# Clearing products left out of a mixture-of-experts prologue, affinities turned between two token halves, and a 24-column tile spread over five tiles

**Trace summary.** How to read it: one execution, slowest core, us unless ns; L and a number is a source line. 1 busy time by engine, 2 the same in 40 slices (tenths; PEclk the granted TensorE clock), 3 DMA queues, 4 the chain that set the end, 5 groups by cost and what they waited for, 6 DMA issues and landing times. The chain is left out here.

```text
span 2928.4 us, 34044 instructions
## 1 busy us (share of the span) xinstructions
PE 2696.2 (92%) x14735; PEld 2080.1 (71%) x14735; DVE 518.5 (18%) x1129; ACT 361.9 (12%) x826; POOL 70.9 (2%) x87
## 2 busy tenths in 40 slices
PE   7998788788887888999998999999999998999999
PEld 5674444344444445888886888888888886888888
DVE  1421001000100001111214411111111223411111
ACT  2320101010101011000113201000000112201000
POOL 0000000000000000000100000000000100000000
PEclk9987878877877788999998999999999998999999
DMA  9567999999999999445551243445345552244440
GB/s 360 204 250 304 428 428 429 428 428 429 428 428 429 428 428 398 142 160 168 149 184 61 84 158 130 146 156 172 130 155 159 153 168 87 87 144 144 130 158 28
DMA packets 251101, 694.29 MB, mean 237 GB/s; under 512 B 12944, under 2 KB 194560, under 8 KB 225920
## 3 DMA queue, kind: packets, MB, share of 16 engines
q1 hardware_dynamic: 248544, 688.54, 62.7%
q10 hardware_dynamic: 2464, 4.39, 0.4%
HBM read 691.85 MB, written 1.05 MB: 237 GB/s over the span
## 5 line engine op out<-in xcount | busy, mean ns | idle before, releaser
L1135 PE MATMUL banks<-ZT,ring 128*128 128x256 f32 x2816 | 624.2, 380 | 0.0
L1135 PEld LDWEIGHTS banks<-ZT,ring 128*128 128x128 f32 x2816 | 535.9, 190 | 73.5 <-issue 0.5
L1035 PE MATMUL banks<-ring,BK 128*32 128x512 f32 x2048 | 275.8, 681 | 124.0 <-DMA ring<-in_w 108.7
L1151 PE MATMUL banks<-ZP,ring 128*128 128x256 f32 x1408 | 316.9, 379 | 0.0
L1151 PEld LDWEIGHTS banks<-ZP,ring 128*128 128x128 f32 x1408 | 267.5, 190 | 36.4
L1035 PEld LDWEIGHTS banks<-ring,BK 128*32 128x32 f32 x2048 | 64.8, 118 | 319.8 <-DMA ring<-in_w 148.1
L1348 PE MATMUL banks<-ZT,ring 128*128 128x256 f32 x1024 | 239.0, 388 | 0.0
L1348 PEld LDWEIGHTS banks<-ZT,ring 128*128 128x128 f32 x1024 | 197.8, 195 | 28.1 <-issue 0.4
L2107 DVE TENSOR_TENSOR ZP<-banks,RB 128x512 f32<-128x512 f32 x88 | 60.8, 691 | 686.9 <-PE banks L1135 686.7
L1064 PE MATMUL banks<-ring,GB 128*32 128x512 f32 x976 | 154.0, 776 | 0.0
L1645 ACT ACTIVATE ZP<-ZP 128x256 f32<-128x256 f32 x88 | 36.6, 416 | 838.2 <-DVE ZP L2107 838.2
(11 more groups left out here) (349 smaller groups left out, 2043.6 us busy)
## 6 DMA issues: line engine op xcount, KB each, us to landing
ring<-in_w SPq DMA_DIRECT2D x189, 2048.0 KB, 20.2
ring<-in_w_in SPq DMA_DIRECT2D x79, 1024.0 KB, 5.3
ring<-in_ffn_w_gate SPq DMA_DIRECT2D x44, 1024.0 KB, 5.4
ring<-in_ffn_w_up SPq DMA_DIRECT2D x44, 1024.0 KB, 7.9
ring<-in_ffn_w_down SPq DMA_DIRECT2D x44, 1024.0 KB, 4.9
ring<-in_w_mod SPq DMA_DIRECT2D x24, 1024.0 KB, 11.5
ring<-in_w_branch SPq DMA_DIRECT2D x16, 1024.0 KB, 5.9
ring<-in_w_out SPq DMA_DIRECT2D x12, 1024.0 KB, 5.0
```

Source lines behind the costliest of these rows:

```text
L1035: last = mm(ps[32 * j:32 * j + 32, 4 + b, :], XE[:, k, :], slot(n)[:, 512 * b:512 * b + 512], start=(k < 4), stop=(k >= 4))
L1135: last = mm(ps[:, 4 + q % 4, 256 * w:256 * w + 256], slot(n + w)[:, 256 * k + P * (q % 2):256 * k + P * (q % 2) + P], ZT[:, k, :], start=( ...
L1151: last = mm(ps[:, c // 2, 256 * (c % 2):256 * (c % 2) + 256], slot(n + 2)[:, D * (q % 2) + P * c:D * (q % 2) + P * c + P], FH[:, q % 4, :] ...
```

**Timings so far.**

- time, median of 3 runs: 2923.59 us (2923.55 to 2929.06)
- the profiled execution's own time, and its span: 2930.21 us, 2928.4 us
- TensorE busy over the span: 92%
- mean granted clock of TensorE over the span: 0.917
- granted clock, DMA share and GB/s, 200 to 228 us (top-k, first gather): 0.66, 0.73, 300
- the same, 228 to 240 us (first expert's first products): 0.80, 0.61, 239
- the same, 240 to 330 us (experts): 0.79, 0.91, 385
- the same, 1412 to 1461 us (layer 0, token tiles 7 to 10 among them): 1.00, 0.60, 150; TensorE busy 49.00 of 49 us
- HBM rate in most of the experts' part: 428 GB/s

**Reference program.**

```python
def expert_choice_ffn(h, w_router, w1, w3, w2):
    aff = jax.nn.softmax((h @ w_router).astype(jnp.float32), axis=-1)
    gate, idx = lax.top_k(jnp.swapaxes(aff, 1, 2), cap)          # cap = 32
    xe = jax.vmap(lambda hb, ib: hb[ib])(h, idx)
    hid = jax.nn.silu(jnp.einsum('becd,edf->becf', xe, w1)) * jnp.einsum('becd,edf->becf', xe, w3)
    ye = jnp.einsum('becf,efd->becd', hid, w2) * gate[..., None].astype(h.dtype)
    ...                                                          # scatter-add of ye

for l in range(DEPTH_2):                                         # 2 layers
    x = x + 0.5 * swiglu(...)
    u = rms_norm(x, mix_norm[l])
    (a_q, a_k, a_v, b_x, b_b, b_c,
     c_q, c_kc, c_vc, c_ks, c_vs, c_kw, c_vw, c_g,               # c_g: 24 gate columns
     d_q, d_k, d_v, d_g, gate_logits) = jnp.split(u @ w_in[l], SPLIT_POINTS, axis=-1)
    ...
```

**Change tried.** Three things. The four products with zeros go, with the buffer of zeros that they read; the first expert's scatter products begin their banks themselves (`start` set in the first half of each bank). The tokens are turned in two halves of 8 transposes: first half, affinities, second half; ScalarE waits for each half by itself, and the turning of the vectors' columns and one early load of the down weights (aside 5) come after the second half. In the layers, the 24 gate columns are laid beside the 1,024 columns of the retention, and the 1,048 are multiplied as five tiles, four of 210 columns and one of 208, in place of four of 256 and one of 24. The sigmoid of the gates becomes an instruction of its own on the data copied out, and the rotation of the retention's heads waits for one more tile.

```diff
-PB_AQ, ..., PB_VW, PB_DQ, PB_DV, PB_G = (
-    0, 512, 640, 768, 1280, 1408, 1536, 1664, 1792, 2304, 2816)
+PB_AQ, ..., PB_VW, PB_G, PB_DQ, PB_DV = (
+    0, 512, 640, 768, 1280, 1408, 1536, 1664, 1792, 1816, 2328)
+TOK_AT = [256 * m for m in range(7)] + [PB_G + 210 * m for m in range(5)] + [PB_W]
+TOK_W = [TOK_AT[m + 1] - TOK_AT[m] for m in range(12)]
...
-            sp.wait_ge(tokens_full, 1)
+            sp.wait_ge(tokens_full, 2)
             sp.wait_ge(unit_done, U_ROUTER + 1)
             load_aside(5)
...
+                for m in range(7, 12):
+                    c0 = C_G + TOK_AT[m] - PB_G
+                    cols(L_TOK + m, w_in2, c0, c0 + TOK_W[m])
...
-            for c in range(KC):
-                for t in range(TT):
+            def turn_tokens(t):
+                for c in range(KC):
                     last = tr(ps[:, 2 * t + c // 4, P * (c % 4):P * (c % 4) + P], RZ[:, c, P * t:P * t + P], ident)
-            last.then_inc(tokens_full, 1)
-            pe.wait_ge(v2_in, 16 * V2_LOADS)
-            tr(ps[:, 7, 0:V2_N], vrow[0:V2_N, :], ident[0:V2_N, 0:V2_N]).then_inc(cols_turned, 1)
+                last.then_inc(tokens_full, 1)
+            turn_tokens(0)
             pe.wait_ge(aff_ready, 1)
             for t in range(TT):
                 last = tr(ps[0:NE, 5, P * t:P * t + P], AFF[:, t, :], ident)
             last.then_inc(afft_full, 1)
-            pe.wait_ge(zeros_set, 1)
+            turn_tokens(1)
+            pe.wait_ge(v2_in, 16 * V2_LOADS)
+            tr(ps[:, 7, 0:V2_N], vrow[0:V2_N, :], ident[0:V2_N, 0:V2_N]).then_inc(cols_turned, 1)
             pe.wait_ge(tokens_out, 4)
-            for b in range(4):
-                mm(ps[:, b, :], ident, zeros, start=True, stop=False, skip_group_check=True)
...
-                              start=False, stop=last_one, skip_group_check=True)
+                              start=(first and c % 2 == 0), stop=last_one, skip_group_check=True)
...
-                    elif m < 11:
+                    elif m < 12:
...
-                        last = tok_tile(ZT, n, 4 + m % 4, 256)
-                    elif m == 11:
-                        last = tok_tile(ZT, n, 4 + m % 4, 24)
+                        last = tok_tile(ZT, n, 4 + m % 4, TOK_W[m])
...
-            act.wait_ge(tokens_full, 1)
             for t in range(TT):
+                act.wait_ge(tokens_full, t + 1)
...
-                tile(11, PB[:, :, PB_G:PB_G + 24], ACT.Sigmoid, n=24)
+                wait_tile(act, 7, TILE_BY, na, nv)
+                fn(PB[:, :, PB_G:PB_G + 24], PB[:, :, PB_G:PB_G + 24], ACT.Sigmoid)
+                tile(11, PB[:, :, TOK_AT[11]:TOK_AT[12]], n=TOK_W[11])
...
                 wait_tile(dve, 8, TILE_BY, na, nv)
+                wait_tile(dve, 9, TILE_BY, na, nv)
...
-            nc.gpsimd.memset(zeros, 0.0).then_inc(zeros_set, 1)
```

More of the change, by code:

```diff
@@ L61 @@
 C_A, C_BX, C_CQ, C_KC, C_KS, C_G, C_DQ, C_DV, C_DG, C_GATES = 0, 768, 2304, 2816, 3072, 3584, 3608, 4120, 4632, 5144
-PB_AQ, PB_AK, PB_AV, PB_CQ, PB_KS, PB_VS, PB_KW, PB_VW, PB_DQ, PB_DV, PB_G = (
-    0, 512, 640, 768, 1280, 1408, 1536, 1664, 1792, 2304, 2816)
-PB_W = PB_G + 24
+PB_AQ, PB_AK, PB_AV, PB_CQ, PB_KS, PB_VS, PB_KW, PB_VW, PB_G, PB_DQ, PB_DV = (
+    0, 512, 640, 768, 1280, 1408, 1536, 1664, 1792, 1816, 2328)
+PB_W = PB_DV + 512
+TOK_AT = [256 * m for m in range(7)] + [PB_G + 210 * m for m in range(5)] + [PB_W]
+TOK_W = [TOK_AT[m + 1] - TOK_AT[m] for m in range(12)]
 NORMED = 1664
@@ L241, in build @@
         aside_in = sem("aside_in")
-        zeros_set = sem("zeros_set")
         unit_done = sem("unit_done")
@@ L443, in build @@
         REPV = BK[0:NE, 320:448]
-        zeros = PBf[:, 4096:4608]
         BB = PBf[:, 4096:5120].rearrange("p (c n) -> p c n", c=KC)
@@ L673, in _ @@
                 ffn(L_FFN1, 0)
-                for i, c0 in enumerate([0, 256, 512, C_CQ, C_CQ + 256, C_KS, C_KS + 256, C_DQ, C_DQ + 256, C_DV, C_DV + 256]):
+                for i, c0 in enumerate([0, 256, 512, C_CQ, C_CQ + 256, C_KS, C_KS + 256]):
                     cols(L_TOK + i, w_in2, c0)
-                cols(L_TOK + 11, w_in2, C_G, C_G + 24)
+                for m in range(7, 12):
+                    c0 = C_G + TOK_AT[m] - PB_G
+                    cols(L_TOK + m, w_in2, c0, c0 + TOK_W[m])
                 for i, c0 in enumerate([C_BX + 256 * j for j in range(6)] + [C_KC]):
@@ L1673, in _ @@
                 for m in (8, 10):
-                    tile(m, PB[:, :, 256 * m:256 * m + 256])
-                tile(11, PB[:, :, PB_G:PB_G + 24], ACT.Sigmoid, n=24)
+                    tile(m, PB[:, :, TOK_AT[m]:TOK_AT[m + 1]], n=TOK_W[m])
+                wait_tile(act, 7, TILE_BY, na, nv)
+                fn(PB[:, :, PB_G:PB_G + 24], PB[:, :, PB_G:PB_G + 24], ACT.Sigmoid)
+                tile(11, PB[:, :, TOK_AT[11]:TOK_AT[12]], n=TOK_W[11])
                 act.wait_ge(head_sums, l + 2)
@@ L2170, in _ @@
                     else:
-                        copy(PB[:, :, 256 * m:256 * m + 256], bank(m)).then_inc(tile_out_v, 1)
+                        copy(PB[:, :, TOK_AT[m]:TOK_AT[m + 1]], bank(m, TOK_W[m])).then_inc(tile_out_v, 1)
                     if m == 7:
```

**Predicted.** TensorE's columns bound the layers' token tiles; a chain of small steps, then the weight stream, bounds the experts. Savings of 5.6 + 3.6 = 9.2 us gave 2914.4 us; predicted 2914.5, 8 times in 10 between 2909 and 2920.5.

**Outcome.** The edit hardly moved the run time (-0.19%).

| | before | changed |
|---|---|---|
| median, lowest and highest of 20 runs each | 2929.14 us (2921.31 to 2934.71) | 2923.73 us (2916.03 to 2925.90) |
| ratio | | 0.9981, 95% interval 0.9973 to 0.9989 |
| the profiled execution's own time, and its span | 2930.21 us, 2928.4 us | 2917.31 us, 2915.5 us |

The change is 5.4 us faster by the medians, 3.2 to 7.9 us by the interval, 0.19%. That is clear of noise, but under 0.2%. The kernel before has a median of 2929.14 us over 20 runs, where the three runs known ahead gave 2923.59 us. The two profiled executions are 12.9 us apart, more than the medians, so they are read here for the length of single steps and not for the sum; 2917.31 us is the second fastest of the changed kernel's 20 runs.

What follows compares the result with a forecast made beforehand.

Steps and rivals of the forecast that it cites:

- second term: Top-k ahead of the experts: affinities copied 1.3 us earlier, slots 2.3 us more without products with zeros; together 3.6 us.
- first term: Layers' token tiles: 1,048 columns in five even tiles take 28.3 us, not 31.1; 2.8 us a layer, 5.6 in two.
- The mechanism behind that term: Ahead of the experts: the weight stream restarts once the first expert frees slots, so a shorter chain moves the whole part forward.
- The feared loss: Gather and first expert: TensorE idles without the products with zeros, its clock rises later; some 10 us lost, about 2925 us.

Runs made afterwards that it cites:

- the top-k part alone: Kernel before with affinities turned between the transpose halves and without the products with zeros, tiles as before: 2928.04 us, before 2929.85, ratio 1.0001.
- the one with twelve products: Kernel before with twelve products with zeros in place of four: 2937.5 us, before 2929.96, ratio 1.0022 (0.9965 not in range; 1.0008 to 1.0037).

**Why the prediction was wrong.**

The forecast was 2914.5 us with a range of 2909 to 2920.5, from a gain of 9.2 us: 5.6 in the layers' token tiles and 3.6 ahead of the experts, and it gave 0.72 to a gain over 0.2%. Measured were 2923.73 us and a gain of 5.4 us, ratio 0.9981 (0.9973 to 0.9989), just within 0.2%. Two numbers of the sum were off: its second term, and the time that it starts from.

**The main cause of the gain is the five even tiles.** With that part alone the kernel took 2924.13 us, before 2929.85 on the same chip, ratio 0.998 (0.9965 to 0.9996): as much as the whole change, within a wide interval. The traces narrow it: from these tiles in layer 0 to the end of the span pass 1483.2 to 1487.8 us in the four executions with even tiles and 1490.8 to 1495.2 in the four with a 24-column tile, by the means 6.1 us more. TensorE has no gap in this stage (busy 57.00 of 57 us in the changed kernel). The 24-column tile took 3.48 us, half of a 256-column tile with a tenth of its columns, 0.22 us for each of its 16 matmuls, where a 256-column one takes 0.43. The timeline shows 28.41 us for the five tiles in layer 0, where they took 31.11: 2.7 us saved, with 2.8 forecast for each layer. In layer 1 they are 28.42 against 31.51 us, but the latter has some lower clock in it.

**That the first term fits so well is in part luck.** By columns it was right, but the narrow tile cost something else, which the forecast did not have. In all four kernels traced with a 24-column tile TensorE's granted clock fell to the lower level right behind it in layer 0 (0.83 as the mean of 1460 to 1470 us in the kernel before), in none of the four with even tiles; in layer 1 in one of four. Over the stretch that holds the five tiles and four more tiles the even ones save 4.5 us with that fall and 2.8 without. Added up, that is 7.3 us where the clock falls in layer 0 alone and 8.9 where it falls in both, against 5.6 forecast. Of this 6.1 us are left at the end by the means of the eight traces, and 5.4 and 5.7 by the medians of the whole change and of the tiles alone; where the rest goes is open.

**The step that failed is the second term of the sum.** That the affinities come earlier and the slots no longer wait for the products with zeros, together 3.6 us, was right at the slots, which came 3.8 us earlier (215.85 us against 219.62). It did not follow what comes behind them. Without the products with zeros TensorE idled under the top-k, for the last 4.5 us ahead of the slots without a break, and its clock stayed at the lower level for longer (0.60 as the mean of 200 to 228 us, before 0.66). The whole gather took 7.03 us in place of 6.05, and the short steps to it 0.3 us more, so the first expert started 2.5 us earlier and not 3.6. In the three kernels traced without any such products the gather took 7.03 to 7.04 us, in the three with four of them 6.05 to 6.17, and with two unread products in the idle stretch 6.08, which shows the cause. In the end the time shows even less: with the top-k part alone the ratio was 1.0001 (0.9989 to 1.0014) and the medians were 1.8 us apart, and the whole change and the tiles alone, 2923.73 and 2924.13 us, differ by 0.4 us. The traces leave it a little more: with the top-k part alone the last expert's output came 1.9 us earlier than before, in one execution. The worth of this part is between nothing and about 3 us, and is not settled more closely.

**The mechanism behind that term stands.** That a shorter chain ahead of the experts moves the whole weight-bound part forward was said, and it does: with one of four rounds of the top-k (24 of 32 tokens left out) the slots came 6.5 us and the first expert 5.2 us earlier than in the kernel before, and the time fell by 7.6 us by the ratio, 0.9974 (0.9962 to 0.9985), and by 6.6 between the medians, with the tiles unchanged. So the term was too large for this change; it was not of the wrong kind. It is also not two gains that add up: with the products with zeros kept and the affinities turned early, the slots came 14.7 us into the stage, against 14.8 before, so the 1.3 us forecast for the affinities exist only once those products are gone.

**The feared loss happened in part.** The forecast's way to the other side was a clock that rises later, at a cost of some 10 us in the first expert's products. The cost came earlier, in the gather, and was 1 us; the first 64 records of the first expert took 9.11 us, before 9.42. The forecast took about half of those records to be at the lower level; it was half of the time but a third of the records, as four of them take 0.85 us at the lower level and 0.43 at the higher. The Trainium skill, page "TensorE: Matmul & The Clock Gate", Part 1, says that the gate follows how busy TensorE has been recently and that the moment of the transition differs from run to run. The traces agree with the first: the same 32 records took 7.03 us with no products under the top-k, 6.08 with two and 3.76 with twelve. No run here shows the second by itself, as there is one trace of each kernel.

**The changed kernel's trace flatters it.** From the first to the second expert's gathered tokens passed 43.2 us in its profiled execution, but 46.2 in the kernel before and with the top-k part alone, with the same instructions in between. Five of the eight traces have 46.1 to 46.3 us there and three 42.5 to 43.2: the changed kernel, the one with a single round and the one with twelve products. Whether that belongs to these kernels or to the executions is not shown. It is 3 us of the 5.5 by which the last expert's output came earlier in that trace.

**The time fell outside of the range because of its base.** The forecast took 9.2 us off 2923.59 us, the median of three runs, two of which were among the faster ones of this kernel: over 20 runs its median was 2929.14 us, and the runs span 13 us. Off that, the forecast gain gives 2919.9 us; and the gain that was measured, taken off 2923.59, gives 2918.2 us, inside the range. The measured time misses the sum's 2914.4 us by 9.3 us; 5.5 of them are the base and 3.8 the gain.

**What to carry to other kernels.**

A float32 matmul of a few columns still costs a good part of a wide one (24 columns 0.22 us, 256 columns 0.43 us): where TensorE has no gap, spread such columns over their neighbours; here that saved 2.8 us for each 24-column tile, and 4.5 where the clock also fell behind it.
